# Residual additions at the layer boundaries moved from VectorE to GpSimd

## The chip, the cores and the metric

The kernel runs on one core of a Trainium2 chip. A core has five engines that run their own instruction queues and meet only through semaphores: TensorE (matrix products), VectorE and ScalarE (elementwise work), GpSimd (elementwise work, and others) and SyncE (which issues transfers here). In the profile they are PE, DVE, ACT, POOL and SP. Data lies in SBUF (128 partitions); matrix products land in PSUM. The metric is the time of one execution on the device in microseconds, the median of a few runs.

## The reference: a two-layer hybrid decoder step

The reference runs two layers over 520 tokens: a prompt of 512 and eight single-token samples, sharing all weights. Cut to what matters here, a layer is:

```
h = x
for li in range(2):
    g = norm_g[li]
    mix = mixer(rmsnorm(h, g[0]))            # layer 0: RWKV-7 and mLSTM; layer 1: retention
    h = h + rmsnorm(mix, g[1])               # boundary n = 0 (layer 0), n = 2 (layer 1)
    f = square(relu(rmsnorm(h, g[2]) @ ffn_up[li])) @ ffn_down[li]
    h = h + rmsnorm(f, g[3])                 # boundary n = 1 (layer 0), n = 3 (layer 1)
    h = h + sigmoid(h @ ple_gate[li]) * (p[li] @ ple_proj[li])
rmsnorm(x, g) = x * rsqrt(mean(x * x) + 1e-6) * g
```

All of it is float32; the outputs are the new h and the recurrent states.

## The kernel before, in words

Activations lie feature-first: 1024 features are eight tiles of 128 partitions by 520 tokens, so a tile is 128x520. Weights come in chunks of 128x1024 floats; most matrix products are done in three passes over high and low parts of both operands, in a reduced-precision float32 format. For these ScalarE makes a rounded copy of an operand (the high part) and VectorE subtracts it from the operand (the low part). L1844 and L1848 do this for each weight chunk, and L1860 is the matrix product of a chunk.

Each of the four boundaries comes at the end of a projection. ScalarE (after the mixers, L379 and L380) or ScalarE and VectorE (after the MLP, L1945 and L1976) take the projection out of PSUM and square it, and GpSimd adds up the squares (`pool_sum`, L386 and L389). TensorE averages over the features (L349), ScalarE takes the root (L357), and VectorE the reciprocal (`rb`, L361). Then `dve_residual` goes over the eight tiles, kt = 0 to 7. For each it scales the projection by gain and `rb` into the scratch tile `tmp[0]` (L406) and adds this to the residual `h` in place (L409), which announces the tile on the semaphore `s_h`. VectorE waits for its own scale before the add, and for its own add before going on. From kt = 2 on, ahead of the scale, it also makes the low part of tile kt - 2 with `low` (L401 at n = 0 and 2, L397 at n = 1 and 3); the last two low parts follow the loop.

What comes behind an added tile differs.

At n = 0 and n = 2 ScalarE runs `act_prenorm`: it waits for the tile, writes the high part times the next gain (L367), then the square (L368), and then announces both on `s_xg`. The low part waits for that. TensorE sums the squares of each tile (L342), all eight in order, and only then starts the MLP's up projection in L1860, whose first tile waits for the low part of each feature tile.

At n = 1 and n = 3 ScalarE runs `act_ple`: it waits for the tile, writes its high part (L1999), which the low part waits for, and copies one tile of the per-layer projection out of PSUM (L2002). TensorE computes that projection (`pe_proj`, L1991) in eight groups with two buffers in PSUM, so group mt waits for the copy of group mt - 2; and behind the eighth group it starts the gate product in L1860, which takes the high and low parts of h.

The order on each engine is written out by hand and each queue runs in order. On GpSimd, after the mixer's own work, there are only the four calls of `pool_sum`. The residual of the prompt and sample inputs is loaded again ahead of n = 0, and VectorE waits for that (`s_x2`). `tmp[1]` is free at the boundaries; the MLP, the mixers and the gates use both scratch tiles at other times.

Of the kernel before, what the change touches and what calls it, by code (L numbers as in the profile page):

```python
# [26 lines left out]
ALU = mybir.AluOpType  # L27
# [4 lines left out]
KD = D // P  # L32
# [168 lines left out]
def program(nc, stop=None, **dram):  # L201

    with ExitStack() as ctx:
# [3 lines left out]
        def sem(name):  # L207
            return ctx.enter_context(nc.semaphore(name))
# [24 lines left out]
        def tiles(t, n=KD, w=T):  # L233
            return t[:, 0:n * w].rearrange("p (k t) -> p k t", t=w)

        hb = [tiles(t) for t in hbuf]
# [6 lines left out]
        rb = rb_t[:, :]  # L243
# [4 lines left out]
        tmp = [tail.take(T), tail.take(T)]  # L248
# [7 lines left out]
        def V(name, i=0, n=1):  # L256
            a, _ = VEC[name]
            return vec[:, a + i:a + i + n]
# [21 lines left out]
        s_h = sem("h_ready")  # L280
        s_res = sem("residual_step")
# [100 lines left out]
        def pool_sum(pool, n):  # L382
            for mt in range(KD):
                pool.wait_ge(s_sq, 8 * n + mt + 1)
                if mt == 0:
                    nc.gpsimd.tensor_copy(ss, sqr[0]).then_inc(s_ss, 1)  # L386
                else:
                    pool.wait_ge(s_ss, 8 * n + mt)
                    nc.gpsimd.tensor_tensor(ss, ss, sqr[mt % 2], ALU.add).then_inc(s_ss, 1)  # L389

        def dve_residual(dve, n, out, h, gain, split=None):
            def low(kt):

                lyr, g = split
                if g is None:
                    dve.wait_ge(s_gh, 8 * lyr + kt + 1)
                    nc.vector.tensor_tensor(hl[:, kt, :], h[:, kt, :], hh[:, 8 + kt, :].bitcast(F32),  # L397
                                            ALU.subtract).then_inc(s_gl, 1)
                    return
                dve.wait_ge(s_xg, 8 * (2 * lyr + 1) + kt + 1)  # L400
                nc.vector.scalar_tensor_tensor(xl[:, kt, :], h[:, kt, :], V("norm_g", g * 8 + kt),  # L401
                                               xh[:, kt, :].bitcast(F32), ALU.mult, ALU.subtract).then_inc(s_xl, 1)
            for kt in range(KD):
                if split and kt >= 2:
                    low(kt - 2)
                nc.vector.scalar_tensor_tensor(tmp[0], out[:, kt, :], V("norm_g", gain * 8 + kt), rb,  # L406
                                               ALU.mult, ALU.mult).then_inc(s_res, 1)
                dve.wait_ge(s_res, 8 * n + kt + 1)
                nc.vector.tensor_tensor(h[:, kt, :], h[:, kt, :], tmp[0], ALU.add).then_inc(s_h, 1)  # L409
                dve.wait_ge(s_h, 8 * n + kt + 1)  # L410
            if split:
                low(KD - 2)
                low(KD - 1)
# [279 lines left out]
        def pool_rwkv(pool):  # L693
            def half(h, g):
                rd, ra, rp, rl, b = rw[h]["dve"], rw[h]["act"], rw[h]["pe"], rw[h]["pool"], halves_of_heads[h]
                bk = lambda n, k=4: rw_bank(h, n, k)

                def after(steps, name, back=0):
                    pool.wait_ge(*steps.at(name, g - back))
                after(rd, "kka")  # L700
                nc.gpsimd.tensor_tensor(b.rkb, uah(0, h, g), b.kp, ALU.mult).then_inc(*rl.step("rk"))
                after(rl, "rk")
                nc.gpsimd.tensor_tensor(b.rkb, b.rkb, bc(V("rk", 2 * h, 2), L), ALU.mult).then_inc(*rl.step("rkw"))
                yield
                after(rd, "ad1")
                nc.gpsimd.tensor_tensor(b.d0t, b.AD[:, :, 0:P], mid(C("bd16"), 4), ALU.mult).then_inc(*rl.step("d0t"))
                nc.gpsimd.tensor_tensor(b.n1t, b.AD[:, :, 0:P], mid(C("n1t"), 4), ALU.mult).then_inc(*rl.step("n1t"))
                yield

            with pool.Fori(0, NG) as g:  # L710
                in_turn(half(0, g), half(1, g))
# [279 lines left out]
        def pe_rwkv1(pe):  # L991
# [41 lines left out]
            for j in range(4):  # L1033
                for b in range(NS):
# [21 lines left out]
            dve=["wia", "wca", "e0", "e1", "e2", "e3", "iwa", "mprev", "kh", "pt", "qi", "hd",  # L1056
                 "hr", "hb", "ho", "c0", "c1", "c2", "c3", "yc", "rinv", "yn", "out"],
# [402 lines left out]
        def pool_in0(pool):  # L1460
            with pool.Fori(0, NA // 2) as i:
                for s in range(2):
                    t = 2 * i + s
                    pool.wait_ge(s_bank, t + 3)
                    nc.gpsimd.tensor_copy(sho[:, ds(t, 1), :].squeeze(1),
                                          ua[:, ds(t, 1), TP:].squeeze(1)).then_inc(s_raw, 1)
            with pool.Fori(0, 4) as i:
                for s in range(2):
                    t = 2 * i + s
                    pool.wait_ge(s_bank, t + NA + 3)  # L1470
                    nc.gpsimd.tensor_copy(cvo[:, ds(t, 1), :].squeeze(1),
                                          ub[:, ds(t, 1), TP - 3:].squeeze(1)).then_inc(s_raw, 1)
# [92 lines left out]
        def by_head(names, last):  # L1565

            heads = [f"{n[1:]}{h - 1}" if n[0] == "-" else f"{n}{h}"
                     for h in range(CH) for n in names if h or n[0] != "-"]
            return heads + [f"{n}{CH - 1}" for n in last]
        re = part("ret", dict(  # L1570
            pe=by_head(["sc", "vr", "-mean", "o", "-var", "v0", "v1", "st"], ["mean", "var"]),
            dve=by_head(["kt", "pt", "qd", "-yc", "-ri", "-yn", "-out", "s"],
                        ["yc", "ri", "yn", "out"]),
# [443 lines left out]
        def dve_ple(dve, lyr, h, hn):  # L2017
            v = nc.vector
            _, t0, _, _, _ = GEMMS[f"gate{lyr}"]
            for mt in range(KD):  # L2020
                e = sqr[mt % 2]
                if mt < KD - 2 or lyr == 0:
                    dve_low(dve, CHUNKS[f"gate{lyr}"], mt + 2)
                dve.wait_ge(s_bank, t0 + mt + 3)
                dve.wait_ge(s_pjc, 8 * lyr + mt + 1)
                v.tensor_tensor(e, e, hid[:, mt, :], ALU.mult).then_inc(s_pl, 1)
                dve.wait_ge(s_pl, 8 * lyr + mt + 1)
                v.tensor_tensor(hn[:, mt, :], h[:, mt, :], e, ALU.add).then_inc(s_hn, 1)
# [46 lines left out]
        s_x2, s_st1 = sem("x_reloaded"), sem("rwkv_sample_state_stored")  # L2075
# [6 lines left out]
        def _(sp):  # L2082
# [21 lines left out]
            def proj_weights(lyr):  # L2104
                _, t0, _, n, _ = GEMMS[f"up{lyr}b"]
                sp.wait_ge(s_tile, t0 + n)
                sp.dma_start(pjw[:, :], dram["pjw"][lyr]).then_inc(s_pj_w, 16)
# [153 lines left out]
        def _(dve):  # L2261
# [17 lines left out]
            dve_rinv(dve, 1)  # L2279
            dve.wait_ge(s_x2, 16)  # L2280
            dve_residual(dve, 0, hb[1], hb[0], 1, (0, 2))
            dve_rinv(dve, 2)
            dve_ffn(dve, 0, hb[1])
            dve_rinv(dve, 3)
            dve_residual(dve, 1, hb[1], hb[0], 3, (0, None))
            dve_ple(dve, 0, hb[0], hb[1])
            dve.wait_ge(s_xg, 24)
# [13 lines left out]
            for c in range(2):  # L2301
                dve_low(dve, FFN_CHUNKS[1], c)
            dve_rinv(dve, 5)
            dve_residual(dve, 2, hb[0], hb[1], 5, (1, 6))
            dve_rinv(dve, 6)
            dve_ffn(dve, 1, hb[0])
# [4 lines left out]
        @block.gpsimd  # L2311
        def _(pool):
            pool_in0(pool)
            pool_rwkv(pool)
            for n in range(4):
                pool_sum(pool, n)


INS = {"vec": (P, NVEC), "con": (P, NCON), "x": (P, KD * T), "w": (NSLAB, P, SLAB), "pjw": (2, P, KP * KD * P),
# [107 lines left out]
```

## Time and profile before

| | us |
|---|---|
| median of 3 timed runs | 2433.37 |
| lowest, highest of them | 2433.04, 2444.71 |
| span of the profiled execution | 2443.2 |
| PE busy | 2193.3 (90%) |
| PE weight loads busy | 2030.0 (83%) |
| DVE busy | 1127.4 (46%) |
| ACT busy | 722.1 (30%) |
| POOL busy | 80.7 (3%) |

The profiled execution is one more execution beside the timed ones; the profile gives its span, from the first instruction to the end of the last, and no other time for it. Busy time is a sum over stages that differ much. The chain of waits follows the work that ended last back in time, at each step to what released it, so a piece of time in it is one that nothing else covered. In a timeline row the first number is the start, the second the duration, and in brackets stands how long the engine was idle before and whose signal ended that.

### The profile page before, as it was taken

To read this page: it belongs to the slowest core of one execution; us is meant where nothing else is said; L and a number is where in the kernel's file an instruction comes from. 1 tells how busy PE (TensorE), PEld (TensorE's weight loads), DVE (VectorE), ACT (ScalarE), POOL (GpSimd) and SP (SyncE) were. 2 spreads that over 40 slices of the span, in tenths; PEclk is the share of its full clock that TensorE was granted. 3 is DMA by queue.
4 is the path that set the end of the run, shared out by engine and by line. 5 is a ranking of instruction groups with operands and counts; after the bars stand their busy time and mean duration, and the time that the engine had idled before them with its cause. 6 is when DMAs were issued, how large, how long until landed. Compare 5 with 4: busy or idle time off the path is not lost.

```text
span 2443.2 us, 39946 instructions
## 1 busy us (share of the span) xinstructions
PE 2193.3 (90%) x15950; PEld 2030.0 (83%) x15950; DVE 1127.4 (46%) x1583; ACT 722.1 (30%) x1040; POOL 80.7 (3%) x90
## 2 busy tenths in 40 slices
PE   8997866686688799999899999999989979999999
PEld 8994755573466699999899997777789969999988
DVE  5663677665442542243356534444354254224234
ACT  3223122222221332232241113333244233224223
POOL 0000111010000000000100000000000100000010
PEclk9997877896558899999999998878789989999999
DMA  5220000002003132323322323232323213232331
GB/s 191 86 89 0 1 0 0 0 0 91 18 1 155 35 94 86 95 89 92 95 69 78 94 83 125 103 137 103 120 86 95 86 52 90 91 95 86 95 95 53
DMA packets 48882, 186.52 MB, mean 76 GB/s; under 512 B 5944, under 2 KB 6456, under 8 KB 47416
## 3 DMA queue, kind: packets, MB, share of 16 engines
q1 hardware_dynamic: 48824, 185.72, 23.5%
q8 instruction: 39, 0.64, 0.1%
q14 instruction: 19, 0.16, 0.0%
HBM read 160.54 MB, written 25.16 MB: 76 GB/s over the span
## 4 chain that ended last, share of the span: by engine, by line
PE 81%; DVE 12%; ACT 3%; issue 3%; POOL 0%; DVEq 0%; DMA 0%; POOLq 0%; ACTq 0%; SPq 0%
PE ps L1860 56%; PE ps L723 4%; PE ps L1741 3%; PE ps L324 2%; PE ps L1779 2%; PE ps L1750 1%; PE ps L1777 1%; PE ps L342 1%; DVE free L406 1%; PE ps L1756 1%; PE ps L1536 1%; DVE slot L1640 1%; PE ps L1519 1%; PE ps L1333 1%; DVE rb L361 1%
## 5 line engine op out<-in xcount | busy, mean ns | idle before, releaser
L1848 DVE TENSOR_TENSOR w_low<-slot,w_high 128x1024 fp32r<-128x1024 f32 x240 | 293.8, 1225 | 497.7 <-ACT w_high L1844 497.7
L1844 ACT ACTIVATE w_high<-slot 128x1024 fp32r<-128x1024 f32 x240 | 254.2, 1061 | 852.1 <-PE ps L1860 852.1
L1860 PE MATMUL ps<-x_high,w_high 128*128 128x260 f32 x2272 | 459.0, 283 | 7.9 <-DVE w_low L1848 7.9
L1860 PE MATMUL ps<-x_high,w_low 128*128 128x260 f32 x2272 | 458.8, 284 | 0.0
L1860 PE MATMUL ps<-x_low,w_high 128*128 128x260 f32 x2272 | 458.0, 283 | 0.0
L1860 PEld LDWEIGHTS ps<-x_high,w_high 128*128 128x128 f32 x2272 | 351.8, 189 | 8.6 <-DVE w_low L1848 8.0
L1860 PEld LDWEIGHTS ps<-x_high,w_low 128*128 128x128 f32 x2272 | 351.3, 189 | 0.0
L1860 PEld LDWEIGHTS ps<-x_low,w_high 128*128 128x128 f32 x2272 | 350.2, 189 | 0.0
L1860 PE MATMUL ps<-hidden_high,w_low 128*128 128x260 f32 x1536 | 309.6, 283 | 0.0
L1860 PE MATMUL ps<-hidden_high,w_high 128*128 128x260 f32 x1536 | 309.3, 282 | 0.0
L1860 PE MATMUL ps<-hidden_low,w_high 128*128 128x260 f32 x1536 | 309.0, 283 | 0.0
L1860 PEld LDWEIGHTS ps<-hidden_high,w_high 128*128 128x128 f32 x1536 | 237.0, 188 | 0.1
L1860 PEld LDWEIGHTS ps<-hidden_high,w_low 128*128 128x128 f32 x1536 | 236.8, 188 | 0.0
L1860 PEld LDWEIGHTS ps<-hidden_low,w_high 128*128 128x128 f32 x1536 | 236.1, 188 | 0.0
L1960 DVE SCALAR_TENSOR_TENSOR free<-ps,rb 128x520 f32<-128x520 f32 x64 | 44.8, 699 | 171.7 <-PE ps L1860 171.7
L342 PE MATMUL ps<-big,con 128*128 128x260 f32 x128 | 41.3, 479 | 32.9 <-ACT big L368 32.9
L1741 PEld LDWEIGHTS ps<-big,slot 128*128 128x128 f32 x384 | 57.6, 237 | 13.8 <-issue 13.2
L342 PEld LDWEIGHTS ps<-big,con 128*128 128x128 f32 x128 | 28.6, 236 | 44.5 <-ACT big L368 31.4
L324 PE MATMUL ps<-big,slot 128*128 128x260 f32 x256 | 59.3, 395 | 5.8 <-DVE big L1117 5.8
L1741 PE MATMUL ps<-big,slot 128*128 x384 | 58.3, 282 | 6.3 <-DVE slot L1640 6.3
L324 PEld LDWEIGHTS ps<-big,slot 128*128 128x128 f32 x256 | 50.3, 197 | 16.0 <-issue 7.4
L386 POOL COPY free<-free 128x520 f32<-128x520 f32 x4 | 3.0, 758 | 1571.7 <-ACT free L379 936.1
(572 smaller groups left out, 2755.6 us busy)
## 6 DMA issues: line engine op xcount, KB each, us to landing
slot<-in_w SPq DMA_DIRECT2D x240, 512.0 KB, 3.6
slot<-in_rst SPq DMA_DIRECT2D x24, 512.0 KB, 4.8
out_rst_o<-slot SPq DMA_DIRECT2D x24, 512.0 KB, 2.9
slot<-in_w SPq DMA_DIRECT2D x2, 2048.0 KB, 11.2
spare<-in_rst SPq DMA_DIRECT2D x8, 512.0 KB, 3.8
out_rst_o<-spare SPq DMA_DIRECT2D x8, 512.0 KB, 2.8
con<-in_con SPq DMA_DIRECT2D x1, 2124.0 KB, 15.8
h_a<-in_x SPq DMA_DIRECT2D x4, 520.0 KB, 5.3
```

What stands on the lines that cost most here:

```text
L324: mm = pe.matmul(ps[:, 2 * par + hf, 0:HALF], slot[s][:, at:at + P], rhs(kt, hf), start=(kt == 0), stop=(kt == nk - 1))
L342: mm = pe.matmul(ps[:, 4 + hf, 0:HALF], C("mean_d"), hid[:, 24 + kt, hf * HALF:(hf + 1) * HALF], start=(kt == 0), stop=(kt == KD - 1))
L361: nc.vector.reciprocal(rb, rt).then_inc(s_rb, 1)
L406: nc.vector.scalar_tensor_tensor(tmp[0], out[:, kt, :], V("norm_g", gain * 8 + kt), rb, ALU.mult, ALU.mult).then_inc(s_res, 1)
L723: mm = pe.matmul(bk(n)[:, hh, :], lhs[:, hh, :], rhs[:, hh, :], start=True, stop=True)
L1333: mm = pe.matmul(ps[:, 6, NS * h + b:NS * h + b + 1], cst[:, h, b, :], ub[:, h, TP + b:TP + b + 1], start=True, stop=True)
L1741: mm = pe.matmul(ps[:, 2, ds((4 * NS * h + NS * e + n) + 2 * g, 1)], ring[2 * (h % 2) + n][:, k, e * P:(e + 1) * P], hid[:, 2 * h + k, ds( ...
L1779: mm = pe.matmul(bk(3)[:, e, :], rS[:, h, k, e * P:(e + 1) * P], QD[:, k, :], start=False, stop=(k == 1))
L1844: nc.scalar.activation(wh[c % 2], raw[c % 4], ACT.Copy).then_inc(s_wh, 1)
L1848: nc.vector.tensor_tensor(wl[c % 2], raw[c % 4], wh[c % 2].bitcast(F32), ALU.subtract).then_inc(s_wl, 1)
L1860: mm = pe.matmul(ps[:, 2 * par + hf, 0:HALF], w[c % 2][:, at], y(kt, hf), start=(start and kt == 0 and w is wh and y is x), stop=(stop and ...
L1960: v.scalar_tensor_tensor(two(tmp[m % 2]), bank(m % 2), 0.0, two(rb), ALU.max, ALU.mult).then_inc(s_bank, 1)
```

## The change

GpSimd gets a new function, `pool_residual`, called after each `pool_sum`. It waits for the scaled tile (`s_res`), adds it to the residual and announces the sum on `s_h`. VectorE keeps the scale, which goes to `tmp[0]` and `tmp[1]` in turn; from the third tile on it waits until GpSimd has added the tile that used the scratch tile before. The scale now stands ahead of the low part of two tiles back, not behind it. For n = 0 GpSimd also waits once for the reloaded input.

```
+        def pool_residual(pool, n, h):
+            for kt in range(KD):
+                pool.wait_ge(s_res, 8 * n + kt + 1)
+                nc.gpsimd.tensor_tensor(h[:, kt, :], h[:, kt, :], tmp[kt % 2], ALU.add).then_inc(s_h, 1)
...
             for kt in range(KD):
+                if kt >= 2:
+                    dve.wait_ge(s_h, 8 * n + kt - 1)
+                nc.vector.scalar_tensor_tensor(tmp[kt % 2], out[:, kt, :], V("norm_g", gain * 8 + kt), rb,
+                                               ALU.mult, ALU.mult).then_inc(s_res, 1)
                 if split and kt >= 2:
                     low(kt - 2)
-                nc.vector.scalar_tensor_tensor(tmp[0], out[:, kt, :], V("norm_g", gain * 8 + kt), rb,
-                                               ALU.mult, ALU.mult).then_inc(s_res, 1)
-                dve.wait_ge(s_res, 8 * n + kt + 1)
-                nc.vector.tensor_tensor(h[:, kt, :], h[:, kt, :], tmp[0], ALU.add).then_inc(s_h, 1)
-                dve.wait_ge(s_h, 8 * n + kt + 1)
...
             for n in range(4):
                 pool_sum(pool, n)
+                if n == 0:
+                    pool.wait_ge(s_x2, 16)
+                pool_residual(pool, n, hb[n // 2])
```

## Rows read from the trace of the kernel before

**Rows 1.** The profile page: its head, and the chain's shares by engine.
```profile
span 2443.2 us, 39946 instructions
...
PE 81%; DVE 12%; ACT 3%; issue 3%; POOL 0%; DVEq 0%; DMA 0%; POOLq 0%; ACTq 0%; SPq 0%
```

**Rows 2.** Two lines of dve_residual: duration in ns (min/median/max), first and last start.
```profile
L406 DVE SCALAR_TENSOR_TENSOR free<-h_b,vec,rb x16: 751/752/760, 816.9 to 1230.4; 128x520 f32<-128x520 f32 x16
...
L397 DVE TENSOR_TENSOR hidden_low<-h_a,hidden_high x8: 699/699/701, 1219.1 to 1232.6; 128x520 fp32r<-128x520 f32 x8
```

**Rows 3.** Timeline of boundary n = 0: start us, duration us, engine, line, operation.
```profile
816.88 0.76 DVE L406 SCALAR_TENSOR_TENSOR free<-h_b,vec,rb 128x520 f32<-128x520 f32 x1
...
819.20 0.70 DVE L409 TENSOR_TENSOR h_a<-h_a,free 128x520 f32<-128x520 f32 x1
...
819.94 0.76 DVE L401 SCALAR_TENSOR_TENSOR x_low<-h_a,vec,x_high 128x520 fp32r<-128x520 f32 x1
...
820.62 0.75 DVE L406 SCALAR_TENSOR_TENSOR free<-h_b,vec,rb 128x520 f32<-128x520 f32 x1
...
832.40 0.70 DVE L409 TENSOR_TENSOR h_a<-h_a,free 128x520 f32<-128x520 f32 x1
...
834.45 1.15 PE L342 MATMUL ps<-big,con 128*128 128x260 f32 x4 [0.30 <-ACT big L368]
```

**Rows 4.** Chain of waits of boundary n = 1: start us, us, engine and what.
```profile
1216.04 0.77 DVE free L406
...
1218.36 0.71 DVE h_a L409
...
1226.91 0.71 DVE h_a L409
...
1228.83 2.02 PE ps L1991 x8
```

**Rows 5.** Timeline of the squares' sum ahead of n = 2, VectorE and GpSimd.
```profile
1958.23 1.23 DVE L1848 TENSOR_TENSOR w_low<-slot,w_high 128x1024 fp32r<-128x1024 f32 x1 [4.54 <-ACT w_high L1844]
...
1958.77 1.86 POOL L389 TENSOR_TENSOR free<-free 128x520 f32<-128x520 f32 x1 [9.67 <-ACT free L379]
...
1969.30 1.28 POOL L389 TENSOR_TENSOR free<-free 128x520 f32<-128x520 f32 x1 [8.67 <-ACT free L379]
```

**Rows 6.** Timeline in the RWKV mixer, VectorE and GpSimd.
```profile
251.94 0.42 DVE L532 TENSOR_TENSOR slot<-free,xg 128x256 f32<-128x256 f32 x1
252.39 0.43 DVE L534 TENSOR_TENSOR slot<-slot 128x256 f32<-128x256 f32 x1
252.73 0.90 DVE L535 TENSOR_TENSOR slot<-free,slot 128x256 f32<-128x256 f32 x1
...
252.54 0.81 POOL L701 TENSOR_TENSOR free<-big,free 128x256 f32<-128x256 f32 x1 [2.66 <-DVE slot L532]
```

**Rows 7.** Timeline in the RWKV mixer, two GpSimd operations in a row.
```profile
262.09 1.27 POOL L706 TENSOR_TENSOR h_a<-pjw,con 128x512 f32<-128x512 f32 x1 [7.98 <-DVE pjw L550]
263.32 1.28 POOL L707 TENSOR_TENSOR h_a<-pjw,con 128x512 f32<-128x512 f32 x1
```

**Rows 8.** Stretches: length, busy PE, PEld, DVE, ACT, POOL; granted clock, DMA.
```profile
816.88:833.10 16.22, 9.85 (x26) 6.24 (x27) 15.70 (x22) 8.80 (x14) 0.00 (x0) 0.71 0.01 6
1216.04:1230.49 14.45, 13.49 (x58) 10.21 (x57) 13.96 (x21) 7.48 (x14) 0.00 (x0) 1.00 0.00 1
1976.99:1993.21 16.22, 9.42 (x28) 6.07 (x28) 15.70 (x22) 8.80 (x14) 0.00 (x0) 0.78 0.00 1
2377.69:2392.14 14.45, 14.19 (x58) 11.13 (x57) 13.97 (x21) 7.49 (x14) 0.00 (x0) 0.92 0.00 0
```

**Rows 9.** Timeline: ScalarE's next weight chunk at n = 0, statistics and chunk at n = 2.
```profile
841.35 1.06 ACT L1844 ACTIVATE w_high<-slot 128x1024 fp32r<-128x1024 f32 x1 [5.12 <-PE ps L1860]
...
1994.55 2.10 PE L342 MATMUL ps<-big,con 128*128 128x260 f32 x4 [1.05 <-ACT big L368]
...
2003.00 1.06 ACT L1844 ACTIVATE w_high<-slot 128x1024 fp32r<-128x1024 f32 x1 [5.70 <-PE ps L1860]
```

## The prediction, made before the changed kernel ran

> **What bounds the kernel now.** I read four views in this order: the page's chain, the lines that the change touches, the chain of waits at each layer boundary, and the timeline where VectorE and GpSimd overlap. The chain is TensorE's for 81% of the span and VectorE's for 12% [rows 1]. A part of VectorE's share lies in the four boundaries that the change touches, where TensorE needs the new residual before it can go on.
>
> The chain of the first boundary (n = 0) shows this directly. It runs through scale (L406, 0.76 us), add (L409, 0.70 us) and low part (L401, 0.76 us), tile after tile, from 816.88 to the end of the eighth add at 833.10. That is 16.22 us, and from the second add at 819.20 to the eighth at 832.40 six periods of 2.20 us [rows 2, 3]. 1.35 us later, after ScalarE's scale and square, TensorE runs the last statistics matmuls and goes straight on into the up projection. So a shift of the **eighth** add at n = 0 and n = 2 shifts TensorE one for one. At n = 1 and n = 3 the low part is a plain subtraction (L397, 0.70 us) [rows 2] and the period is 2.14 us, four of them between the second add at 1218.36 and the sixth at 1226.91. There ScalarE's copy behind the **sixth** add releases the last proj group, behind which the gate starts. That add ends 1227.62 - 1216.04 = 11.58 us after the first scale [rows 4].
>
> **The change part by part.**
>
> Removed from VectorE: 32 adds, eight per boundary, and its own waits around them. Added on GpSimd: 32 adds of the same 128x520 shape. GpSimd's add of that shape, L389, takes 1.28 us undisturbed [rows 5]. Two adds in a row start 1.23 us apart at 512 columns [rows 7]; scaled by 520/512 I estimate 1.25 us.
>
> If the engines were free of each other, VectorE would need only two starts a tile. Where nothing is waited for they follow each other at 0.68 us (the low part at 819.94, the next scale at 820.62 [rows 3]), so 1.36 us a tile, and the change would win. The question is what they cost each other, and the trace of before shows it on both sides.
>
> GpSimd behind VectorE: L1848, which reads two operands from SBUF, runs 1958.23 to 1959.46. A GpSimd add that starts at 1958.77 takes 1.86 us instead of 1.28 and ends at 1960.63 [rows 5]. Taking off 1.28, it worked from 1959.35 on, 0.11 us before VectorE's end. VectorE behind GpSimd: L535, with two SBUF operands of 256 columns, takes 0.90 us beside a GpSimd operation, where the like L532 took 0.42. It ends at 253.63, so it worked from 253.21, 0.14 us before GpSimd's end at 253.35 [rows 6]. GpSimd had asked at 252.54, while L534 ran, and went ahead of L535: the one that waits goes next, though VectorE had another instruction ready. So the two take turns. Scale (projection, rb) and both low parts (residual, high part) read two operands from SBUF, so I take this for all of them. The trace has no scalar_tensor_tensor against a GpSimd add; the nearest rows are these tensor_tensor ones.
>
> The new period, from the start of one GpSimd add: the next scale begins 1.28 - 0.15 = 1.13 us later (0.14 rounded up); the low part 0.68 behind that, still ahead of the next add, which can ask only when the scale's 0.76 us are over; that add starts 0.11 before the low part's end, 0.65 (L401) or 0.59 (L397) after its start. Sum **2.46 us** at n = 0 and 2, **2.40 us** at n = 1 and 3, against 2.20 and 2.14.
>
> The first tiles, from the first scale at 0: second scale from 0.68, first add from 1.33 to 2.61, second add from 2.58 to 3.86 (it is queued already, so the third scale waits for it: the new wait for a free scratch tile is met at about 2.6, but the turn comes at 2.58 + 1.13 = 3.71). Low part from 4.39, third add ends at 6.32 (6.26 with L397). The eighth add then ends at 6.32 + 5 x 2.46 = 18.62, **+2.40** against 16.22. The sixth at n = 1, 3 ends at 6.26 + 3 x 2.40 = 13.46, **+1.88** against 11.58. Sum: 2 x 2.40 + 2 x 1.88 = **+8.6 us**.
>
> What hangs on it costs nothing more. Queued behind VectorE's new wait is the low part of the tile two back; it is ready anyway, since its add ended more than a tile earlier and ScalarE with its release took 1.35 us. On GpSimd nothing is queued behind the adds until the next boundary's squares, a whole matmul stage away. The one-time wait for the reloaded x repeats one that VectorE passed without idling at 816.88 [rows 3]. The last low part at n = 1, 3 comes at about 6.26 + 5 x 2.40 = 18.26 for its add, plus some 1.4 us, 19.7; the gate starts at 14.45 + 1.88 = 16.33 [rows 8] and reads it after seven eighths of its first tile, which takes 5.75 us at the higher clock (835.60 to 841.35 [rows 3, 9]), so not before 21.3.
>
> Bounds. If neither hand-over overlaps, a tile costs the bare durations: 0.76 + 0.76 + 1.28 = 2.80, or 2.74. The eighth add ends at 1.44 + 2 x 1.28 + 6 x 2.80 = 20.80 (+4.58), the sixth at 1.44 + 2 x 1.28 + 4 x 2.74 = 14.96 (+3.38): +15.9 us. If the engines did not hold each other up at all, the sum is that of the first rival, -10.2 us. I take the middle value since it uses the overlaps the rows show.
>
> The Trainium skill, in SBUF — State Buffer, section "Who interferes with whom", says that a VectorE instruction with two SBUF inputs and a GpSimd instruction that reads SBUF exclude each other, whichever starts first holding the shared port for its whole instruction. By that rule taken strictly the sum would be the +15.9 us bound; the rows show the port given over 0.11 to 0.14 us before the profiled end, which makes it +8.6.
>
> **Against which time.** The durations come from one profiled execution with a span of 2443.2 us [rows 1]. The median of the timed runs is 2433.37 us, 9.8 below that span, and one of the three was at 2444.71. The boundaries are a difference of instruction times, so I add the sum to the median: 2433.37 + 8.6 = **2442.0 us**, +0.35%. A measurement of this kernel can tell about 0.5% (12.2 us) from no change, so this counts as no change, close to slower.
>
> **The rivals.**
>
> *The engines do not hold each other up* (scale instructions read differently from the tensor_tensor rows). Then the adds follow each other at about 1.4 us: scale and low part take 1.36 us of VectorE, and the low part must follow ScalarE 1.35 us behind its add, and the third scale must wait for the first add; followed tile by tile the eighth add ends near 11.75 us, 4.5 earlier, twice. At n = 1 and 3 TensorE cannot follow: it was busy for 13.49 and 14.19 of the 14.45 us up to the gate's start, so at most 0.96 and 0.26 are to be had [rows 8]. Sum -10.2: **2423.2 us**. For it: no row shows a scalar_tensor_tensor beside GpSimd. Against: three kinds of row that agree on tensor_tensor. Chance 0.11; it reaches past -0.5% only with 2 us more.
>
> *The turns cost their full durations* (or hand-overs between three instructions are dearer than between two): +15.9, **2449.3 us**, slower. It decides from 12.2 - 8.6 = 3.6 us on, which over the 2 x 5 + 2 x 3 = 16 periods behind the third adds is 0.23 us more in each. For it: a wait of three parties at each turn is new. Against: the overlaps in rows 5 and 6. Chance 0.17.
>
> *TensorE's clock.* The granted clock was 0.71 and 0.78 over the n = 0 and 2 stretches, where TensorE worked in short groups with idle time between, 1.00 and 0.92 at n = 1 and 3 [rows 8]; those are mixes of the 1.2 and 2.4 GHz levels. From the last statistics matmul to ScalarE's L1844 behind the first up tile it took 841.35 - 834.45 = 6.90 us at n = 0 but 2003.00 - 1994.55 = 8.45 at n = 2, where those matmuls took 2.10 us instead of 1.15: the lower level costs 1.55 us there [rows 3, 9]. With gaps 0.26 us longer in every tile the three other boundaries could also start at the lower level: 3 x 1.55 on top of 8.6 is +13.2, **2446.6 us**, slower. It could as well be higher at n = 2, -1.55. Chance that at least most of it comes, 0.12.
>
> **How the numbers follow.** Forecast 0.60, no holding-up 0.11, full durations 0.17, clock 0.12. The forecast's own range, with a clock level more or less at one or two boundaries (1.55 each) and some 0.05 us per turn either way, is 2437 to 2446. For 8 in 10 I go to 2434 below, which leaves out the first rival, and to 2451 above, which takes in both slower ones. Chances: slower by over 0.5%, 0.29, the two slower rivals; faster, 0.07, a part of the first rival with runs that happen to lie low; within 0.5%, 0.64.
>
> **What would show it.** In the changed kernel GpSimd's residual adds should start about 2.4 to 2.5 us apart from the third on and be recorded longer than 1.28 us (they ask about 0.5 us before VectorE lets go); scales should be recorded at about 1.2 us or more with the low parts still near 0.7 to 0.76. From the first scale to the eighth add's end at n = 0 should be about 18.6 us. Spacing of 1.4 us, with scales at 0.75, would prove the first rival; 2.8 the second. The clock shows in the same distance from the last statistics matmul to L1844: 6.9 or 8.45. I am wrong if VectorE's instructions run at their old durations beside GpSimd's, or if the gate at n = 1 and 3 starts no later than before.

## The result and the profile after

The changed kernel took 2451.82 us (median of 20 runs, 2442.37 to 2454.18); the kernel before, run beside it, 2443.03 us (20 runs, 2432.92 to 2446.48). The ratio is 1.0041, interval 1.003 to 1.0051: slower by 0.41%, where +0.35% was forecast. The time itself lies 0.8 us above the forecast's range, since the forecast stood on a median of three that two of this kernel's shorter runs had set.

The profiled execution after, answering to [rows 1]: the chain's shares are unchanged but for 1% that is now GpSimd's, while issue falls from 3% to 2%.

```profile
span 2450.5 us, 39919 instructions
...
PE 81%; DVE 12%; ACT 3%; issue 2%; POOL 1%; DVEq 0%; DMA 0%; ACTq 0%; SPq 0%; POOLq 0%
```

The timeline of boundary n = 0 after, VectorE, GpSimd and TensorE (start, duration, engine, line), answering to [rows 3]. The scale is now L411, GpSimd's add L394, the low part L406.

```profile
815.02 1.43 DVE L411 SCALAR_TENSOR_TENSOR free<-h_b,vec,rb 128x520 f32<-128x520 f32 x2
815.93 2.90 POOL L394 TENSOR_TENSOR h_a<-h_a,free 128x520 f32<-128x520 f32 x2 [6.79 <-DVE free L411]
817.63 1.76 DVE L411 SCALAR_TENSOR_TENSOR free<-h_b,vec,rb 128x520 f32<-128x520 f32 x1 [1.17 <-POOL h_a L394]
819.31 0.75 DVE L406 SCALAR_TENSOR_TENSOR x_low<-h_a,vec,x_high 128x520 fp32r<-128x520 f32 x1
819.47 1.73 POOL L394 TENSOR_TENSOR h_a<-h_a,free 128x520 f32<-128x520 f32 x1 [0.64 <-DVE free L411]
819.98 1.78 DVE L411 SCALAR_TENSOR_TENSOR free<-h_b,vec,rb 128x520 f32<-128x520 f32 x1
821.69 0.75 DVE L406 SCALAR_TENSOR_TENSOR x_low<-h_a,vec,x_high 128x520 fp32r<-128x520 f32 x1
821.84 1.73 POOL L394 TENSOR_TENSOR h_a<-h_a,free 128x520 f32<-128x520 f32 x1 [0.64 <-DVE free L411]
...
831.33 1.74 POOL L394 TENSOR_TENSOR h_a<-h_a,free 128x520 f32<-128x520 f32 x1 [0.64 <-DVE free L411]
...
834.41 2.10 PE L342 MATMUL ps<-big,con 128*128 128x260 f32 x4 [0.28 <-ACT big L368]
```

Read one turn: the add that starts at 819.47 ends at 821.20. The scale that starts at 819.98 is recorded at 1.78 us, 1.03 more than in [rows 3], and ends at 821.76; with 0.75 of work it began at 821.01, 0.19 us before the add's end. The low part follows at 821.69 and ends at 822.44. The next add asks at 821.84, is recorded at 1.73 and ends at 823.57, so with 1.28 of work it began at 822.29, 0.15 before the low part's end. The period is 2.37 us (821.84 - 819.47), and the eighth add ends at 833.07, 18.05 us after the first scale, against 16.22 [rows 3].

The chain of waits of boundary n = 1 after (start, us, engine and what), answering to [rows 4]. The scales in it are there with their time behind GpSimd in them; the sixth add ends at 1231.13, 13.07 us after the first scale, and the period is 2.31 us.

```profile
1218.06 0.77 DVE free L411
...
1222.43 0.61 DVE hidden_low L402
1223.04 1.70 DVE free L411
1224.74 0.61 DVE hidden_low L402
1225.35 1.70 DVE free L411
...
1229.45 1.68 POOL h_a L394
...
1232.33 2.02 PE ps L1995 x8
```

The stretches from the first scale to the eighth add (n = 0, 2) and to the gate (n = 1, 3), with columns as in [rows 8]:

```profile
815.02:833.07 18.05, 10.27 (x27) 6.65 (x28) 16.78 (x15) 8.80 (x14) 13.31 (x8) 0.69 0.02 8
1218.06:1234.02 15.96, 13.16 (x58) 10.03 (x56) 14.79 (x14) 7.33 (x14) 11.35 (x7) 1.00 0.00 1
1981.76:1999.81 18.05, 10.19 (x27) 6.58 (x28) 16.78 (x15) 8.80 (x14) 13.38 (x8) 0.69 0.01 2
2383.53:2399.48 15.95, 14.08 (x59) 10.69 (x57) 14.77 (x14) 7.32 (x13) 11.35 (x7) 0.95 0.00 0
```

At n = 0 and 2 VectorE issues 7 instructions fewer (eight adds gone, one more low part in time) and is recorded busy for longer, 16.78 us against 15.70. The time moved from its adds into its waits for GpSimd, which count as busy.

Answering to [rows 9], ScalarE's weight chunk at n = 0, the last statistics matmul and the chunk at n = 2:

```profile
843.37 1.06 ACT L1848 ACTIVATE w_high<-slot 128x1024 fp32r<-128x1024 f32 x1 [6.21 <-PE ps L1864]
...
2001.15 1.90 PE L342 MATMUL ps<-big,con 128*128 128x260 f32 x4 [0.27 <-ACT big L368]
...
2008.84 1.06 ACT L1848 ACTIVATE w_high<-slot 128x1024 fp32r<-128x1024 f32 x1 [5.14 <-PE ps L1864]
```

From the last statistics matmul to the chunk n = 0 now takes 843.37 - 834.41 = 8.96 us against 6.90, and n = 2 7.69 against 8.45. The last statistics matmuls at n = 0 are recorded at 2.10 us, not 1.15 as in [rows 3]. The lower clock level now meets the start of n = 0's up projection, and less of n = 2's than before: over these stretches (columns as in [rows 8]) the granted clock was 1.00 and 0.81 before and is 0.76 and 0.90 after. First the kernel before, then the changed one:

```profile
834.45:841.35 6.90, 6.90 (x54) 6.78 (x55) 4.14 (x2) 0.60 (x1) 0.00 (x0) 1.00 0.00 0
1994.55:2003.00 8.45, 8.45 (x54) 8.07 (x55) 4.14 (x2) 0.61 (x2) 0.00 (x0) 0.81 0.01 2
```
```profile
834.41:843.37 8.96, 8.96 (x54) 8.58 (x55) 4.14 (x2) 0.61 (x2) 0.00 (x0) 0.76 0.00 0
2001.15:2008.84 7.69, 7.69 (x54) 7.37 (x55) 4.14 (x2) 0.61 (x2) 0.00 (x0) 0.90 0.01 2
```

**A ruler free of the spread.** A second profile of each kernel (labels before_look and after_look) shows where runs of one kernel differ. The stretches, columns as in [rows 8], are a part of layer 0's mixer (mostly the last of its input projections, L1860) and everything from the first boundary's reciprocal to the end; first the kernel before, then its second profile, then the changed kernel and its second.

```profile
147.89:248.44 100.55, 78.67 (x486) 65.22 (x484) 38.93 (x66) 31.36 (x42) 0.00 (x1) 0.84 0.10 29
...
813.45:2443.20 1629.75, 1554.44 (x11740) 1487.29 (x11740) 690.77 (x835) 513.84 (x696) 33.12 (x24) 0.94 0.29 91
```
```profile
147.68:242.43 94.75, 72.87 (x486) 60.53 (x484) 38.95 (x66) 31.36 (x42) 0.01 (x2) 0.89 0.10 31
...
804.73:2434.40 1629.67, 1554.38 (x11740) 1487.20 (x11740) 690.90 (x835) 513.87 (x696) 33.12 (x24) 0.94 0.28 91
```
```profile
811.59:2450.50 1638.91, 1559.40 (x11740) 1490.47 (x11740) 695.05 (x803) 514.68 (x696) 85.93 (x56) 0.94 0.27 90
```
```profile
805.71:2444.60 1638.89, 1559.44 (x11740) 1490.48 (x11740) 694.86 (x803) 513.94 (x696) 85.96 (x56) 0.94 0.27 90
```

The two profiles of the kernel before differ by 8.8 us in span and by 0.08 us behind the first reciprocal. All of the difference lies ahead of the boundaries, 5.80 of it in that part of the mixer, 486 matmuls, in which the granted clock was 0.84 in one and 0.89 in the other. TensorE's busy time there differs by the same 5.80 us, VectorE's by 0.02. From the first reciprocal to the end the change costs 1638.91 - 1629.75 = **+9.16 us** in the first pair and +9.22 in the second. I use this stretch for the experiments too and call it the tail.

Two things beside the boundaries' own work move the tail. From the last statistics matmul to the chunk the kernels of all six experiments take 6.90 to 6.95 us at n = 0 and n = 2, at a granted clock of 1.00; so n = 2's clock (8.45 us before) counts 1.5 us in favour of each of them against the kernel before. And a stretch of layer 1 that no edit touches, between the reciprocals behind n = 1 and ahead of n = 2, takes 685.89 to 689.25 us from kernel to kernel (686.20 before), though it repeats within 0.03 us in a second profile of the same kernel. Between two tails, then, a difference of one to three microseconds need not come from the adds.

### The profile page after: what moved, and what is told of

Its sections match the earlier page's. It is cut to its first block, busy times and chain, and to the rows that moved or that the text cites. A ratio compares the mean times of both kernels' runs of the same rounds, so it can differ in the third digit from the quotient of the medians.

```text
span 2450.5 us, 39919 instructions
## 1 busy us (share of the span) xinstructions
PE 2195.8 (90%) x15950; PEld 2031.3 (83%) x15950; DVE 1131.9 (46%) x1551; ACT 723.3 (30%) x1040; POOL 133.5 (5%) x122
## 4 chain that ended last, share of the span: by engine, by line
PE 81%; DVE 12%; ACT 3%; issue 2%; POOL 1%; DVEq 0%; DMA 0%; ACTq 0%; SPq 0%; POOLq 0%
PE ps L1864 56%; PE ps L727 4%; PE ps L1745 3%; PE ps L324 2%; PE ps L1783 2%; DVE free L411 2%; PE ps L1754 1%; PE ps L1781 1%; PE ps L342 1%; PE ps L1760 1%; DVE slot L1644 1%; PE ps L1540 1%; PE ps L1523 1%; PE ps L1337 1%; DVE rb L361 1%
## 5 line engine op out<-in xcount | busy, mean ns | idle before, releaser
L1745 PEld LDWEIGHTS ps<-big,slot 128*128 128x128 f32 x384 | 55.9, 231 | 13.8 <-issue 13.2
L324 PEld LDWEIGHTS ps<-big,slot 128*128 128x128 f32 x256 | 50.3, 197 | 15.9 <-issue 7.4
```

The costliest lines, as they stand in the source:

```text
L324: mm = pe.matmul(ps[:, 2 * par + hf, 0:HALF], slot[s][:, at:at + P], rhs(kt, hf), start=(kt == 0), stop=(kt == nk - 1))
L1745: mm = pe.matmul(ps[:, 2, ds((4 * NS * h + NS * e + n) + 2 * g, 1)], ring[2 * (h % 2) + n][:, k, e * P:(e + 1) * P], hid[:, 2 * h + k, ds( ...
```

## The experiments

**idle_adds.** The kernel before with eight GpSimd adds at each boundary that nothing uses. VectorE waits for them only ahead of its last low part.

```diff
+        def pool_other(pool, n):
+            pool.wait_ge(s_rb, 2 * n + 2)
+            for kt in range(KD):
...
+                nc.gpsimd.tensor_tensor(hid[:, a + kt % 2, :], ss, sqr[0], ALU.add).then_inc(s_oth, 1)
```

> The kernel before, with eight additional GpSimd adds at each boundary whose sums nothing uses: they read the squares' tiles and write an unused tile, and start when VectorE has its reciprocal. No instruction of the boundary waits for them until its last low part, by when they are over. Theory (the two engines take turns at SBUF): each of these adds pushes one VectorE instruction back by about 0.95 us (start to start 0.60 + 1.28 - 0.19 = 1.69 us with an add between, 0.73 without), so VectorE's scales, adds or low parts are recorded at up to 1.8 us, eight times per boundary, the eighth residual add comes some 7.6 us later, and the kernel takes about 30 us more than before, near 2473 us. Rival (the loss comes from passing the tile to GpSimd and back by semaphore, or from GpSimd's slower add): nothing changes, within 3 us of before, and VectorE's instructions keep 0.70 to 0.76 us.

Measured: 2472.96 us, ratio 1.0132 (1.0107 to 1.0158); tail 1660.82, +31.1. VectorE at n = 0 (timeline): the first eight instructions are recorded at 1.66 to 1.88 us, the ninth, when GpSimd is done at 821.94, at 0.75.

```profile
808.72 1.88 DVE L416 SCALAR_TENSOR_TENSOR free<-h_b,vec,rb 128x520 f32<-128x520 f32 x1
810.63 1.66 DVE L419 TENSOR_TENSOR h_a<-h_a,free 128x520 f32<-128x520 f32 x1
...
820.84 1.66 DVE L411 SCALAR_TENSOR_TENSOR x_low<-h_a,vec,x_high 128x520 fp32r<-128x520 f32 x1
822.42 0.75 DVE L416 SCALAR_TENSOR_TENSOR free<-h_b,vec,rb 128x520 f32<-128x520 f32 x1
...
808.76 13.18 POOL L398 TENSOR_TENSOR big<-free 128x520 f32<-128x520 f32 x8 [5.94 <-DVE rb L361]
```

No tile changes hands here, so the loss needs neither a semaphore nor a slow add on the path: one GpSimd add beside VectorE costs VectorE a turn, 31.1 / 32 = 0.97 us. The rival falls.

**rb_in_psum.** The changed kernel, the reciprocal in PSUM: `rb_post(n)` is a place there, `two` views a tile as two halves, and the scale's two operands change places.

```diff
-            nc.vector.reciprocal(rb, rt).then_inc(s_rb, 1)
+            if r % 2:
+                nc.vector.reciprocal(rb_post(r // 2), two(rt)).then_inc(s_rb, 1)
...
-                nc.vector.scalar_tensor_tensor(tmp[kt % 2], out[:, kt, :], V("norm_g", gain * 8 + kt), rb,
-                                               ALU.mult, ALU.mult).then_inc(s_res, 1)
+                nc.vector.scalar_tensor_tensor(two(tmp[kt % 2]), rb_post(n), V("norm_g", gain * 8 + kt),
+                                               two(out[:, kt, :]), ALU.mult, ALU.mult).then_inc(s_res, 1)
```

> The changed kernel with one difference: the reciprocal that scales the projection is written to PSUM, so the scale reads one operand from SBUF and one from PSUM; the low parts still read two from SBUF. Theory (turns only between instructions of which VectorE's reads two operands from SBUF): scales are recorded at 0.7 us, low parts stretch instead at some places, the period from add to add falls from 2.37 to about 1.74 us, the eighth add at n = 0 and 2 comes 3.4 us earlier, the sixth at n = 1 and 3 1.9 us earlier: 10.6 us less than the changed kernel, about 4 less than before. Rival (hand-overs by semaphore or GpSimd's own pace set the period): no change from the changed kernel within 2 us, adds still 2.3 to 2.4 us apart.

Measured: 2437.75 us, ratio to before 0.9984 (0.9968 to 0.9999); tail 1624.78, 14.1 less than the changed kernel and 5.0 less than before. Timeline of VectorE and GpSimd at n = 0:

```profile
814.96 1.43 DVE L417 SCALAR_TENSOR_TENSOR free<-ps,vec,h_b 128x520 f32<-128x520 f32 x2
...
820.95 8.55 POOL L400 TENSOR_TENSOR h_a<-h_a,free 128x520 f32<-128x520 f32 x5 [1.31 <-DVE free L417]
...
823.16 0.75 DVE L417 SCALAR_TENSOR_TENSOR free<-ps,vec,h_b 128x520 f32<-128x520 f32 x1
824.01 0.93 DVE L412 SCALAR_TENSOR_TENSOR x_low<-h_a,vec,x_high 128x520 fp32r<-128x520 f32 x1
824.87 0.75 DVE L417 SCALAR_TENSOR_TENSOR free<-ps,vec,h_b 128x520 f32<-128x520 f32 x1
```

The scale is back at 0.75 us beside the same adds, and the period is 1.71 us (1.74 forecast). The eighth add ends 829.50 - 814.96 = 14.54 us after the first scale, 3.5 us earlier than in the changed kernel, where 3.4 was forecast; that the whole is 14.1 us and not the 10.6 forecast comes mostly from the clock, which gives back 2.06 us at n = 0 and 0.74 at n = 2. So the price hangs on whether VectorE's instruction reads one operand from SBUF or two. The Trainium skill says so in SBUF — State Buffer, "Who interferes with whom": a VectorE instruction with at most one SBUF input, outside its two-port modes, does not contend with GpSimd. This trace agrees (0.75 us with one SBUF operand, 1.78 with two).

**gp_low_last.** The changed kernel, the low parts behind the last add.

```diff
-                if split and kt >= 2:
-                    low(kt - 2)
...
+                dve.wait_ge(s_h, 8 * n + KD)
+                for kt in range(KD):
+                    low(kt)
```

> The changed kernel with one difference: VectorE makes the eight low parts behind the last add, not between the scales. Theory (turns): only the scale stands between two GpSimd adds, the period falls to 1.13 + 0.60 = 1.73 us, the eighth add comes at about 14.2 us after the first scale instead of 18.05. At n = 0 and 2 that is 3.8 us less than the changed kernel and 2.0 less than before; at n = 1 and 3 the gate now waits for the first low part, behind the eighth add, and starts at about 15 us, 1 us earlier than in the changed kernel and 0.5 later than before. Sum 9.6 us less than the changed kernel, 3 less than before. Rival (GpSimd's own pace, hand-overs): the period stays at 2.3 us or above, and the gates at n = 1 and 3 start some 3 us later than in the changed kernel.

Measured: 2439.92 us, ratio 0.9997 (0.9982 to 1.0013); tail 1627.28, 11.6 less than the changed kernel, 2.5 less than before. Adds on GpSimd at n = 0 go in pairs 3.61 us apart, 1.81 each (forecast 1.73), since two scratch tiles let two adds run behind each other:

```profile
821.90 2.97 POOL L394 TENSOR_TENSOR h_a<-h_a,free 128x520 f32<-128x520 f32 x2 [0.64 <-DVE free L411]
825.51 2.98 POOL L394 TENSOR_TENSOR h_a<-h_a,free 128x520 f32<-128x520 f32 x2 [0.64 <-DVE free L411]
```

With the low part gone from between the adds the period falls from 2.37 to 1.81 us. So each VectorE instruction with two SBUF operands between the adds costs its own part of the period.

**two_scratch.** The change without GpSimd: two scratch tiles and a new order, adds on VectorE. The low part is that of three tiles back; in the change it is two.

```diff
+            for kt in range(KD + 1):
+                if kt < KD:
...
+                    nc.vector.scalar_tensor_tensor(tmp[kt % 2], out[:, kt, :], V("norm_g", gain * 8 + kt), rb,
+                                                   ALU.mult, ALU.mult).then_inc(s_res, 1)
+                if kt:
+                    dve.wait_ge(s_res, 8 * n + kt)
+                    nc.vector.tensor_tensor(h[:, kt - 1, :], h[:, kt - 1, :], tmp[(kt - 1) % 2],
+                                            ALU.add).then_inc(s_h, 1)
+                if split and kt >= 3:
+                    low(kt - 3)
```

> The other part of the change alone: VectorE keeps the adds, but with two scratch tiles in turn and without the waits for its own last result, the order being scale, add of the tile before, low part of three tiles back. By the durations it issues an instruction every 0.68 us: the eighth add ends 20 x 0.68 + 0.70 = 14.3 us after the first scale at n = 0 and 2 instead of 16.22, the sixth 15 x 0.68 + 0.70 = 10.9 us at n = 1 and 3 instead of 11.58. Theory (all of the change's loss is GpSimd's part): about 5 us less than before, 2438. Rival (the new order itself loses, for instance since the low parts come later): not less than before.

Measured: 2438.46 us, ratio 0.998 (0.9965 to 0.9995); tail 1625.24, 4.5 less than before, although the layer-1 stretch between the reciprocals behind n = 1 and ahead of n = 2, which no edit touches, took 689.25 us there and 686.20 before. The eighth add ends 13.94 us after the first scale (14.3 forecast):

```profile
814.60 1.43 DVE L407 SCALAR_TENSOR_TENSOR free<-h_b,vec,rb 128x520 f32<-128x520 f32 x2
...
827.85 0.69 DVE L411 TENSOR_TENSOR h_a<-h_a,free 128x520 f32<-128x520 f32 x1
```

The order gains; GpSimd's part of the change loses more. It also puts rb_in_psum in its place: with GpSimd's adds and the reciprocal in PSUM the eighth add comes at 14.54 us, later than here, and the two tails are within 0.5 us. The 5.0 us gained there are thus no more than the order gives without GpSimd.

**dve_low_last** (two scratch tiles, adds on VectorE, low parts last) **and psum_low_last** (GpSimd adds, with the edits of rb_in_psum and gp_low_last together).

> Two scratch tiles, VectorE keeps the adds, and all low parts behind the last add. No GpSimd instruction and no low part stands between scale and add, so the eighth add ends 15 x 0.68 + 0.70 = 10.9 us after the first scale instead of 16.22, at n = 0 and 2 5.3 us earlier; the eight low parts then run at 0.68 us each while TensorE takes 0.72 us per feature tile, so they keep ahead of it. At n = 1 and 3 TensorE's own projection bounds the gain to about 1.0 and 0.3 us. Theory: about 11.8 us less than before. Rival (TensorE waits for the late low parts): 6 us less or none, with TensorE idle behind the last statistics matmul.

> GpSimd adds as in the changed kernel, with both causes of its turns taken away at once: the reciprocal in PSUM, so the scale reads one SBUF operand, and the low parts behind the last add. Theory (turns only against VectorE instructions with two SBUF operands): nothing stands in GpSimd's way, its adds follow each other at about 1.25 us and take 1.28 us, scales 0.7; the eighth add ends about 10.9 us after the first scale, 5.3 us earlier than before at n = 0 and 2, and as far as TensorE's projection lets it (1.0 and 0.3 us) at n = 1 and 3: about 12 us less than before, 20 less than the changed kernel. Rival (GpSimd's hand-over has a price of its own): adds more than 1.5 us apart although nothing holds them, 5 us less than before or none.

Measured: dve_low_last 2430.98 us, ratio 0.9948 (0.9931 to 0.9965), tail 1618.87, 10.9 less than before; psum_low_last 2425.96 us, ratio 0.9936 (0.992 to 0.9951), tail 1615.97, 13.8 less. Both beat both kernels. Timelines at n = 0, dve_low_last's first scales, last adds and low parts, then psum_low_last's scales and adds:

```profile
813.96 1.43 DVE L407 SCALAR_TENSOR_TENSOR free<-h_b,vec,rb 128x520 f32<-128x520 f32 x2
...
823.74 1.31 DVE L411 TENSOR_TENSOR h_a<-h_a,free 128x520 f32<-128x520 f32 x2
825.08 5.46 DVE L401 SCALAR_TENSOR_TENSOR x_low<-h_a,vec,x_high 128x520 fp32r<-128x520 f32 x8
```
```profile
809.07 1.43 DVE L417 SCALAR_TENSOR_TENSOR free<-ps,vec,h_b 128x520 f32<-128x520 f32 x2
809.97 10.02 POOL L400 TENSOR_TENSOR h_a<-h_a,free 128x520 f32<-128x520 f32 x8 [6.80 <-DVE free L417]
...
815.03 0.76 DVE L417 SCALAR_TENSOR_TENSOR free<-ps,vec,h_b 128x520 f32<-128x520 f32 x1 [0.49 <-POOL h_a L400]
```

With nothing in its way GpSimd does eight adds in 10.02 us, 1.25 us apart, as estimated in the prediction, and takes every one over from VectorE by semaphore: no price of the hand-over shows. The eighth add ends 10.92 us after the first scale (dve_low_last: 11.09). Of the 2.9 us between the two tails 1.64 lie in the untouched layer-1 stretch (687.53 and 685.89 us), so at most 1.3 are left for GpSimd's adds.

**before_look and after_look**, the two kernels again.

> The kernel before once more, for a second profile of it. Theory on the spread of its runs (2433 to 2446 us): TensorE's granted clock falls differently in the mixers' and boundaries' short groups, so a run that is some us shorter or longer than the one shown has its difference in stretches where the clock changes, not in those where TensorE is busy at the higher level throughout. Rival: transfers, with the difference in stretches in which TensorE waits for weights.

> The changed kernel once more, for a second profile of it, to be read beside the second one of the kernel before. Theory: the boundaries repeat the first profile within 0.1 us on VectorE and GpSimd (18.05 us from the first scale to the eighth add at n = 0), and only the first matmuls behind them differ, by the granted clock. Rival: the turns between the engines fall differently from run to run, so the eighth add moves by 0.5 us or more.

Their tails are above (medians 2436.98 and 2451.7 us of eight runs each). The spread lies in layer 0's mixer, the larger part of it where the clock differs, as the first theory had it; the rival falls there, since TensorE was busy longer by as much as the stretch was longer and did not wait more. The turns repeat to the hundredth: from the first to the second reciprocal of n = 0 25.60 and 25.59 us, where the kernel before took 22.81 both times. The second half of after_look's expectation missed: the first matmuls behind the boundaries do not differ between its two profiles either (377.43 and 377.44 us from there to the reciprocal of n = 1, against 376.34 before).

## Why the prediction was right or wrong

**Against which time: wrong, and the step that put the time out of the range.** "So I add the sum to the median" took 2433.37 us, and the prediction had the warning in the same paragraph: its profiled span was 9.8 us above that median. That span is in fact further off: the time of a run lies 1.8 us above its span (2452.27 against 2450.5 for the profiled run of the changed kernel), so by estimate that execution took 2445.0 us, 11.6 above the median. Two of those three runs lay at 2433, among the shortest of this kernel; before_look shows how such a spread comes about ahead of the boundaries. Over 20 runs the median is 2443.03, 9.7 us more than the term that the prediction used; with the sum on top that is 2451.6, against 2451.82.

**The turns: mechanism right, the term too large.** Forecast +8.6 from 2.40 and 1.88 us; measured +1.83, +1.49, +1.83 and +1.49 (18.05 against 16.22, and gates 15.94 us behind the first scale against 14.45), +6.6. The mis-sized term is the overlap at a hand-over: 0.19 and 0.15 us where the rows of before gave 0.14 and 0.11, so the period was 2.37 and 2.31 us and not 2.46 and 2.40. scalar_tensor_tensor takes turns as tensor_tensor did, the gap that the prediction named.

**The clock: left out of the sum, and it made up for that.** n = 0 lost 2.06 us behind its statistics, n = 2 gained 0.76. What put the lower level there no run shows. Longer gaps at each tile, the prediction's reason, cannot be all of it: the kernel before had the lower level at n = 2 (granted clock 0.81) and not at n = 0 (1.00), though its eight adds took 16.22 us at both. Another 1.28 us is lost in the layer-1 stretch that the change does not touch, first before, then after:

```profile
1287.35:1973.55 686.20, 650.06 (x4568) 602.39 (x4566) 302.59 (x408) 206.60 (x290) 13.62 (x8) 0.89 0.31 100
```
```profile
1290.85:1978.33 687.48, 652.27 (x4568) 603.96 (x4566) 302.78 (x408) 206.87 (x290) 13.63 (x8) 0.89 0.29 100
```

TensorE is busy 2.2 us longer there with as many matmuls, which speaks for the clock, but these rows give 0.89 for both and the cause stays open. 6.6 + 2.06 - 0.76 + 1.28 = 9.2, the measured 9.16. That the total came near 8.6 is partly chance.

**The rivals.** No holding-up: falls (idle_adds, and scales at 1.78). Full durations, +15.9: falls, the hand-overs overlap more, not less. The clock rival came at one boundary of three (n = 0).

**What hangs on it costs nothing: right.** At n = 1 and 3 ScalarE's wait behind the sixth add set the gate and the late low parts did not: the first gate tile runs from 1234.00 to the chunk at 1240.11, 6.11 us, as before (1230.49 to 1236.62, 6.13).

## What to carry to other kernels

Moving work from VectorE to GpSimd frees VectorE only as far as VectorE's remaining instructions do not read two operands from SBUF; here one operand moved to PSUM turned a loss of 9.2 us into a gain of 5.0. But a gain within 0.5 us of that came without GpSimd, from the order and a second scratch tile alone. So before moving anything, look at the order: what TensorE waits for (the last add) stood behind work that it needs later (the low parts), and two scratch tiles with the low parts put last gained 10.9 us without a second engine; GpSimd's adds on top of that brought at most 1.3 more. And add a difference to the time of the execution that it was read from, or to a median over enough runs to hold all the levels at which its times lie.

## What the runs showed of the hardware that was not expected

By recorded end less bare duration, a GpSimd add and a VectorE instruction in alternation each begin their work 0.15 to 0.19 us before the other's recorded end, more than the 0.11 to 0.14 us in the rows of before. And one stretch of the mixer took 94.75 us in one run and 100.55 in another with identical instructions, TensorE being busy 5.80 us longer at a granted clock of 0.84 instead of 0.89, both mixes of its 1.2 and 2.4 GHz levels.
